# Hybrid attention and convolution layer on eight cores: first weights issued ahead of GpSimd's branch, first units in the order in which their data lands, attention in blocks of two steps, shifted copies inside SBUF

## What was changed

1. The tables `cf`, `cb` move from ScalarE's queue to GpSimd's. GpSimd issues them and the first weight panel before it branches on the half; for that `wring` is one tensor for both halves. ScalarE issues what is left of token group 0.
2. Token group 2 (`xl` 8 to 11) is gated by the second quarter of panel 1 in place of panel 2, and panel 2 by the landing of piece 9. The casts and sums of pieces 8 to 11 and the glu units are reordered: panel 2 comes after group 2 of panels 0 and 1.
3. Each convolution's shifted copies are 16 transfers from SBUF to SBUF (32 partitions each); the write to the scratch `usc` in HBM and the 4 loads from it go.
4. Attention goes in blocks of two steps: both `qk`, half of the block's pieces, `pv`, the other half, `pv`. `ET` has four buffers in place of three; masks are placed by step.

```diff
+def first_weights(eng, cfs, cbs, wring, sides, io):
     for out, src, name in ((cfs[:, 0:CF_N], io["cf"], 'cf'), (cbs, io["cb"], 'cb')):
         load = eng.dma_start(out=out, in_=src)
...
+    eng.wait_ge(sides[0][2].sem('x02'), 16)
+    for c in range(4):
+        load = eng.dma_start(out=wring[:, 1024 * c:1024 * (c + 1)], in_=io["wp"][0, :, 1024 * c:1024 * (c + 1)])
...
             @block.scalar
-                first_tables(eng, cfs, cbs, sides, io)
...
             @block.gpsimd
+                first_weights(eng, cfs, cbs, wring, sides, io)
                 both(eng, lambda s: gpsimd(eng, s[0], s[1], s[2], s[3], io))
```

```diff
         self.loaded.update((0, 1, 2))
-        add('w', 0, ('x02', 0), None)
         add('xl', 4, ('W01', 0))
         for i in range(5, 8):
             add('xl', i, None)
         add('w', 1, ('xs5', 5), None)
-        add('w', 2, None, None)
         for i in range(4):
             own_run(i)
-        add('xl', 8, ('W21', 2))
+        add('xl', 8, ('W11', 1))
         for i in range(9, 12):
             add('xl', i, None)
+        add('w', 2, ('xs1', 9), None)
...
         glu(1, 0)
         add('fac', 1)
+        own_run(8)
         glu_ev(0, 1)
         glu(1, 1)
+        own_run(9)
         glu_ev(1, 0)
-        glu(2, 0)
+        own_run(10)
         glu_ev(1, 1)
-        own_run(8)
-        glu(2, 1)
-        own_run(9)
-        glu_ev(2, 0)
-        own_run(10)
         own_run(11)
-        glu_ev(2, 1)
         glu(0, 2)
         add('cols', 2)
         glu(1, 2)
         add('fac', 2)
         glu_ev(0, 2)
-        add('shift', 0)
+        add('shift', 0, gnum[0, 2])
         add('wd', 0)
+        glu(2, 0)
+        glu_ev(1, 2)
+        glu(2, 1)
+        glu_ev(2, 0)
         glu(2, 2)
-        glu_ev(1, 2)
+        glu_ev(2, 1)
```

```diff
         elif what == 'shift':
...
-            w.wait_ge(*made('usc%d' % cc))
+            w.wait_ge(*made('gluU', n))
             for i in range(4):
-                eng.dma_start(out=M.u4[32 * i:32 * i + 32, :, 0:NU - 3], in_=v[:, :, i:i + NU - 3]).then_inc(*landed('u4', cc, i))
+                for j in range(4):
+                    eng.dma_start(out=M.u4[32 * i:32 * i + 32, j, 0:NU - 3],
+                                  in_=M.uT[32 * j:32 * j + 32, cc, i:i + NU - 3]).then_inc(*landed('u4', cc, i, j))
```

```diff
-        def stream():
-            qk(0)
-            qk(1)
-            for n in range(len(pairs)):
-                run_masks()
-                if n + 2 < len(pairs):
-                    qk(n + 2)
-                run_zlate()
-                pump()
-                yield
-                pv(n)
...
+        def block(n, pieces):
+            run_masks(n + 1)
+            for k in (n + 2, n + 3):
+                if k < len(pairs):
+                    qk(k)
+            first = len(pieces) // 2
...
+            for k, share in ((n, pieces[:first]), (n + 1, pieces[first:])):
+                run_zlate()
+                pump()
+                for piece in share:
+                    piece()
+                    spent('pe', 0.8)
+                    pump()
+                if k == n + 1:
+                    run_masks(n + 2)
+                pv(k)
...
-            if n >= 3:
-                w.wait_ge(*made('pv', n - 3))
-            eng.activation(out=M.ET[n % 3][:, :, 0:cols], ...
+            if n >= 4:
+                w.wait_ge(*made('pv', n - 4))
+            eng.activation(out=M.ET[n % 4][:, :, 0:cols], ...
```

More of the change, by code:

```diff
@@ L191, in skip, with memory @@
         return self
-def memory(nc, H, ps, mem, cfs, cbs, r1a):
+def memory(nc, H, ps, mem, cfs, cbs, wring, r1a):
     NO, NH, NU, NX, HALO, NT, NK = H.no, H.nh, H.nu, H.nx, H.halo, H.nt, H.nk
@@ L206, in memory @@
     hTx_a = sb("hTx", 16 * NX, BF16) if NX else None
-    wring = sb("wring", 16384, BF16)
     zoz_a = sb("zoz", NT * 1024, BF16)
@@ L291, in memory @@
     VA = [m.bf(NK * 260).rearrange("p (m h e) -> p m h e", m=NK, h=2) for k in range(2)]
-    ET = [m.bf(1024).rearrange("p (c n) -> p c n", c=2) for k in range(3)]
+    ET = [m.bf(1024).rearrange("p (c n) -> p c n", c=2) for k in range(4)]
     osb = [m.f32(128 * NT).rearrange("p (i n) -> p i n", i=NT) for k in range(4)]
@@ L390, in glu_ev @@
             add('glu_ev', cc, g, gnum[cc, g])
-        for i in range(4):
-            if i not in H.x0:
-                add('xl', i, None)
         self.loaded.update((0, 1, 2))
-        add('w', 0, ('x02', 0), None)
         add('xl', 4, ('W01', 0))
@@ L466, in next_conv @@
             if c + 1 < 8:
-                add('shift', c + 1)
+                add('shift', c + 1, gnum[c + 1, 2])
                 add('wd', c + 1)
@@ L622, in run_zlate, with run_masks @@
                     return
-        def run_masks():
-            while masks:
+        def run_masks(upto):
+            while masks and masks[0][0] <= upto:
                 add('mask', *masks.pop(0))
@@ L670, in finalize @@
                         lazy.append((h - 1, ready, 0.28, ('osc', x, i)))
-        def stream():
-            qk(0)
-            qk(1)
-            for n in range(len(pairs)):
-                run_masks()
-                if n + 2 < len(pairs):
-                    qk(n + 2)
+        def block(n, pieces):
[4 more added lines that the diff above has]
+            first = len(pieces) // 2
+            if not pairs[n][6] and len(pieces) % 2:
+                first += 1
+            for k, share in ((n, pieces[:first]), (n + 1, pieces[first:])):
                 run_zlate()
                 pump()
-                yield
-                pv(n)
[L683 to L686, removed]
+                for piece in share:
[5 more added lines that the diff above has]
+                pv(k)
+                if pairs[k][6] and pairs[k][1] == NS - 1 and pairs[k][0] + 2 < 8:
+                    add('load_head', pairs[k][0] + 2)
         def turns(h, ids):
@@ L709, in zc @@
             return [lambda c=c: piece(c) for c in range(4)]
-        att = stream()
+        assert len(pairs) % 8 == 0
         per = len(pairs) // 4
+        qk(0)
+        qk(1)
         for q in range(4):
@@ L735, in attention @@
                 fill.append(lambda: self.merge_panel(3))
[L736 to L743, removed]
-                    pump()
-                    done += 1
+            done, many = 0, per // 2
+            spread = many - (1 if H.fill[q][-1][0] == 'v' else 0)
+            for k in range(many):
+                upto = min(len(fill), int(round(len(fill) * (k + 1.0) / spread)))
+                block(per * q + 2 * k, fill[done:upto])
+                done = upto
             assert done == len(fill)
-        for _ in att:
-            raise AssertionError
         run_zlate(True)
@@ L847, in tiles_of, with x_piece @@
     return [c, c + 128, c + n - 128]
+def x_piece(io, base, c, n, q):
+    at = (base + c) * D + 512 * n * q
+    return io["xf"][at:at + 512 * n].rearrange("(p a n) -> p a n", p=128, a=4)
 def tensor(eng, H, M, book, plan, ps):
@@ L923, in tensor @@
             w.wait_ge(*made('wdg', cc))
-            w.wait_ge(*made('u4', cc, 3))
+            w.wait_ge(*made('u4', cc, 3, 3))
             for th, (c, n) in enumerate(H.fg):
@@ L1023, in tensor @@
                 for c in range(2):
-                    mm = eng.matmul(bank(4 + sub, 129, 256 * c), lhsT=M.ET[n % 3][:, c, o:o + 128], rhs=M.VA[slot][:, kt, hl, 0:129],
+                    mm = eng.matmul(bank(4 + sub, 129, 256 * c), lhsT=M.ET[n % 4][:, c, o:o + 128], rhs=M.VA[slot][:, kt, hl, 0:129],
                                     start=(begin and c == 0), stop=(end and c == 1))
@@ L1109, in scalar @@
     pairs = plan.pairs
+    for i in range(4):
+        if i not in H.x0:
+            eng.dma_start(out=M.xp[i], in_=x_piece(io, 0, *H.xg[0], i)).then_inc(*book.landed('xs%d' % i, i))
     for what, *a in plan.units:
@@ L1218, in scalar @@
             w.wait_ge(*made('qk', n))
-            if n >= 3:
-                w.wait_ge(*made('pv', n - 3))
-            eng.activation(out=M.ET[n % 3][:, :, 0:cols], in_=ps[:, 512 * pb:512 * pb + 1024].rearrange("p (c n) -> p c n", c=2)[:, :, 0:cols],
+            if n >= 4:
+                w.wait_ge(*made('pv', n - 4))
+            eng.activation(out=M.ET[n % 4][:, :, 0:cols], in_=ps[:, 512 * pb:512 * pb + 1024].rearrange("p (c n) -> p c n", c=2)[:, :, 0:cols],
                            func=AF.Exp, scale=0.125).then_inc(*done('exp', n))
@@ L1508, in vector @@
             n, k, o = a
-            ev = M.ET[n % 3][:, :, o:o + 128]
+            ev = M.ET[n % 4][:, :, o:o + 128]
             w.wait_ge(*made('exp', n))
@@ L1676, in first_x @@
         load.then_inc(sem, by)
-def first_tables(eng, cfs, cbs, sides, io):
+def first_weights(eng, cfs, cbs, wring, sides, io):
     for out, src, name in ((cfs[:, 0:CF_N], io["cf"], 'cf'), (cbs, io["cb"], 'cb')):
@@ L1683, in first_tables @@
             sem, by = s[2].landed(name)
+        load.then_inc(sem, by)
+    eng.wait_ge(sides[0][2].sem('x02'), 16)
+    for c in range(4):
```

(25 more changed lines are left out.)

## The program it belongs to

```python
h = rms_norm(x, norm_pre_w, 1e-6)                       # x: (4, 2048, 2048) float32
q, k, v, z_a, u_glu, z_c, ga, gc = split(h @ w_in)      # 1024 1024 1024 1024 2048 1024 2048 2048
q, k = partial_rotary(q), partial_rotary(k)             # 8 heads x 2 maps x 64, v: 8 heads x 128
o = (softmax(q1 k1) - lam * softmax(q2 k2)) @ v         # causal
y_attn = (rms_norm(o) * (1 - lam_init) * silu(z_a)) @ w_o_attn
u = u_glu + b_glu
u = u[:, :1024] * sigmoid(u[:, 1024:])                  # GLU
u = causal_depthwise_conv(u, w_dw) + b_dw               # 31 taps, 1024 channels
u = silu(layer_norm(u)) * silu(z_c)
y_conv = u @ w_pw2 + b_pw2
m = sigmoid(ga) * y_attn + sigmoid(gc) * y_conv
out = x + rms_norm(m @ w_out, norm_post_w)
```

## Baseline

| what | before |
|---|---|
| time, median of 3 | 1145.53 us (lowest 1145.5, highest 1252.03) |
| profiled execution: time, span of the slowest core | 1143.03 us, 1141.5 us (core 1) |
| spans, half 0 (cores 0, 2, 4, 6) | 1133.7, 1133.5, 1135.8, 1132.7 us |
| spans, half 1 (cores 1, 3, 5, 7) | 1141.5, 1136.0, 1135.4, 1141.1 us |
| busy on core 1 | PE 1077.3 us (94%), DVE 514.7 (45%), ACT 388.4 (34%), POOL 119.6 (10%) |
| PE busy in 0 to 60, 60 to 120, 120 to 300, 300 to 800, 800 to 1142 us (core 1) | 27.95, 50.54, 172.58, 491.91, 334.29 us |
| busy share of the 16 DMA engines in 0 to 15, 15 to 30, 30 to 45, 45 to 60 us (core 1) | 0.63, 0.87, 0.97, 1.06 |
| PE at line 911 (`glu`, 24 units of 32 matmuls) | 108.8 us |
| ScalarE at line 1221 (the exponential, one per attention step) | x192, 979 ns each |

### Its profile

One profiled execution on the slowest core, in us unless ns is written; L12 is line 12 of the kernel. 1 busy time (PEld: TensorE's weight loads), 2 busy tenths in 40 slices (PEclk: granted clock), 3 DMA queues, 4 the chain that ended last, 5 costly groups with the idle time before them and its releaser, 6 DMA issues.

```text
span 1141.5 us, 21831 instructions; the slowest of 8 cores (1132.7 to 1141.5 us)
## 1 busy us (share of the span) xinstructions
PE 1077.3 (94%) x8326; PEld 660.6 (58%) x8326; DVE 514.7 (45%) x1180; ACT 388.4 (34%) x567; POOL 119.6 (10%) x212
## 2 busy tenths in 40 slices
PE   1788998989999999999999999999999999999997
PEld 1565666855555577766766765545555555554443
DVE  3663564648765222336345355553333333331434
ACT  3432344542101014666666566721111111110211
POOL 0211101101100000011011012101110111000000
PEclk9898999999999999999999999999999999999999
DMA  7969786967653342022032144016447865446544
GB/s 177 195 162 169 167 189 141 194 139 169 137 109 76 77 109 38 29 42 62 28 64 33 35 90 88 5 34 111 60 77 124 148 118 88 94 71 185 148 148 147
DMA packets 54833, 121.93 MB, mean 107 GB/s; under 512 B 6080, under 2 KB 19648, under 8 KB 51648
## 3 DMA queue, kind: packets, MB, share of 16 engines
q0 software_dynamic: 27648, 62.93, 34.0%
q1 hardware_dynamic: 26496, 56.81, 16.5%
q10 hardware_dynamic: 576, 0.70, 0.2%
HBM read 168.05 MB, written 15.27 MB: 161 GB/s over the span
## 4 chain that ended last, share of the span: by engine, by line
PE 86%; DMA 6%; DVE 3%; issue 3%; ACT 1%; SPq 0%; POOL 0%; DVEq 0%; ACTq 0%; POOLq 0%
PE ps L1061 17%; PE ps L878 14%; PE ps L991 11%; PE ps L1100 8%; PE ps L1024 7%; PE ps L911 5%; PE ps L1004 5%; PE ps L1081 4%; PE ps L1068 4%; PE ps L948 4%; PE ps L1035 3%; DMA r<-xf 2%; PE ps L932 2%; DMA wring<-wp 2%; DMA r<-usc 1%
## 5 line engine op out<-in xcount | busy, mean ns | idle before, releaser
L1221 ACT ACTIVATE r<-ps 128x1024 bf16<-128x1024 f32 (+2 forms) x192 | 185.3, 979 | 104.1 <-PE ps L1004 104.1
L1061 PE MATMUL ps<-hTo,wring 128*128 128x448 bf16 x1024 | 198.9, 352 | 0.0
L1645 POOL DMA_DIRECT2D wring<-wp x176 | 93.7, 553 | 739.8 <-PE ps L1061 189.0
L1061 PEld LDWEIGHTS ps<-hTo,wring 128*128 128x128 bf16 x1024 | 100.2, 98 | 93.3
L1024 PE MATMUL ps<-r 128*128 128x129 bf16 x1456 | 114.3, 220 | 4.8 <-DVE r L1516 3.4
L911 PE MATMUL ps<-hTo,wring 128*128 128x320 bf16 (+1 forms) x768 | 108.8, 304 | 9.0 <-DVE r L1389 3.1
L1247 ACT ACTIVATE zoz<-zoz 128x448 f32<-128x448 f32 x64 | 36.7, 576 | 236.1 <-DVE zoz L1581 236.1
L1024 PEld LDWEIGHTS ps<-r 128*128 128x128 bf16 x1456 | 93.9, 97 | 25.8 <-issue 13.4
L911 PEld LDWEIGHTS ps<-hTo,wring 128*128 128x128 bf16 x768 | 76.2, 101 | 40.4 <-issue 13.1
L878 PE MATMUL ps<-hTo,wring 128*128 128x448 bf16 x512 | 98.3, 352 | 0.0
L1581 DVE TENSOR_TENSOR zoz<-ps,R 128x448 f32<-128x448 f32 x64 | 39.8, 624 | 101.2 <-PE ps L1061 100.5
(11 more groups left out here) (146 smaller groups left out, 1128.3 us busy)
## 6 DMA issues: line engine op xcount, KB each, us to landing
wring<-wp POOLq DMA_DIRECT2D x176, 256.0 KB, 7.2
hTx<-wop POOLq DMA_DIRECT2D x8, 1024.0 KB, 14.3
r<-usc SPq DMA_DIRECT2D x32, 231.2 KB, 8.3
hTo<-xr SPq DMA_DIRECT2D x7, 1024.0 KB, 7.2
r<-xf SPq DMA_DIRECT2D x7, 640.0 KB, 10.0
r<-xf SPq DMA_DIRECT2D x14, 320.0 KB, 4.2
rb<-xf SPq DMA_DIRECT2D x14, 320.0 KB, 4.5
r<-ks SPq DMA_DIRECT2D x8, 512.0 KB, 4.5
```

Of the source, the lines that this page charges most:

```text
L1061: mm = eng.matmul(bank(b0 + k, n), lhsT=wv[:, dc, cs], rhs=M.hTo[:, dc, H.halo + c0:H.halo + c0 + n], start=(dc == 0), stop=(dc == 15))
L1221: eng.activation(out=M.ET[n % 3][:, :, 0:cols], in_=ps[:, 512 * pb:512 * pb + 1024].rearrange("p (c n) -> p c n", c=2)[:, :, 0:cols], func ...
L1645: eng.dma_start(out=M.wring[:, 4096 * slot + 1024 * c:4096 * slot + 1024 * (c + 1)], in_=io["wp"][k, :, 1024 * c:1024 * (c + 1)]).then_inc ...
```

## On the chip

New time over old: 1.0077, so slower.

| what | before | after |
|---|---|---|
| time, median of 6 runs each | 1145.51 us (1143.24 to 1252.03) | 1164.19 us (1151.47 to 1256.9) |
| ratio of the undisturbed runs | | 1.0077, 95% interval 1.0049 to 1.0106 |
| profiled execution: time, span of the slowest core | 1143.03 us, 1141.5 us (core 1, half 1) | 1153.61 us, 1152.0 us (core 6, half 0) |
| spans, half 0 | 1133.7, 1133.5, 1135.8, 1132.7 us | 1151.1, 1148.1, 1147.9, 1152.0 us |
| spans, half 1 | 1141.5, 1136.0, 1135.4, 1141.1 us | 1133.2, 1132.4, 1130.6, 1136.5 us |

Several of the changed kernel's runs were disturbed by the chip's slower state, so its median stands above the ratio, which leaves them out. The kernel became 0.8% slower, and the two halves moved in opposite directions: half 1 gained 5.3 us in the mean of its four cores, half 0 lost 15.9 us and now ends last.

What follows compares the result with a forecast made beforehand. The prediction took TensorE, 94% busy, to bound the kernel, with gains only from its 64 us of idle time and attention's matmul changes. Start 6, copies 5 and attention 5 made 16 us off 1145.5: 1129.5 us, range 1114 to 1142.

Steps and rivals of the forecast that it cites:

- The start: Start of the kernel: earlier group 2 pieces and first panel, less two later glu units, gain some 6 us on either half.
- its first term: At the start, the largest wait was taken as that for token group 2's sums, 24.1 us at its longest.
- 15 us of earlier transfers: Group 2's pieces at the start: 10 to 11 us off for the order of loads and 4 for the branch.
- two units of 4.5 us: Two glu units that filled PE's time before the wait for group 2 now come after it, 4.5 us each.
- The 5.28 us in which GpSimd issued nothing: At the start, the first weight panel leaves without this 5.28 us in which GpSimd issued nothing.
- The copies: First convolution: its 5.0 us wait for the scratch goes, with one hop in place of two and two more units ahead.
- the term that later copies have time to land: Convolutions after the first: their copies have three glu units in which to land.
- The feared side: Convolutions on half 1: sixteen small copies outlast the 14 us between convolutions; eight waits of 4 us give back 32, ending at 1161 us.
- Attention: Attention blocks: two `qk` in a row save a change of tile shape, 5 us on half 1, about half on half 0.
- the estimate of 0.05 us a block: Attention: one change of tile shape saved in each block, estimated at 0.05 us, over 96 blocks on half 1.

## Looking back

### Why the prediction was wrong

The forecast was 1129.5 us, 6 us from the start, 5 from the convolution's copies, 5 from attention. Measured was a kernel 0.8% slower. The main cause is the reorder at the start on half 0: it moved two projection units of panel 2 from before the sums of token group 2 to behind them, out of a stretch in which TensorE otherwise waits. They are 10.5 us of work on half 0, and the sums hardly came earlier there (76.7 and 76.5 us). With the units and casts alone put back, half 0's first convolution came 8.2 us earlier (109.7 in place of 117.9 us); with the reorder alone added to the old kernel it came 8.4 us later. Half 0 had been 4.6 us ahead of half 1 (1133.9 and 1138.5 us, means); it lost 15.9 us and became the end.

- **The start, forecast as a gain of 6 us "on either half": this step failed, at its first term.** It took the longest wait for a group's sums, 24.1 us, for that of group 2, and put 15 us of earlier transfers against two units of 4.5 us. A table of waits adds up a line's waits and gives no place: those 24.1 us ran from the start of the span to the first matmul, over group 0. For group 2 TensorE had waited 2.33 us on core 1 and not at all on core 0, because panel 2's units filled the time. So there was next to nothing to gain: in two runs with the old order of units and casts, half 1's first convolution stood at 95.7 us with group 2 loaded early and at 95.2 with the old loads (attention, behind it, differed too). The two units that moved behind the sums were forecast at 4.5 us each, half 1's mean; on half 0 they are 5.2 us each and paid in full. From the matmul over the sums to the first convolution every profiled core of half 0 took 30.9 us with the old order of units and 41.4 to 41.5 with the new one. Against these 10.5 us stand 2.1 us by which the reorder alone brought the sums forward.
- **What sets group 2's sums.** The forecast took the whole of an earlier landing off the sums. On half 1 the pieces were asked for 13.4 us earlier (core 1), and the sums came from 71.7 to 65.4 us; with the old order of loads alone they went back to 72.5. On half 0 the pieces were asked for 5.6 us earlier (core 0, 37.64 in place of 43.28), and the sums did not move (76.7 and 76.5 us); the old order of loads left them at 76.8. The order on ScalarE and VectorE binds: the casts of group 2 stood behind the copy of group 1's factor (the scale of its tokens in the normalization), for which ScalarE idled 10.06 us on core 0 and 8.74 on core 1, with piece 9 already in SBUF. Four casts moved ahead of the factors brought half 0's sums and first convolution 6.5 us forward with the same loads, 3.5 us of it already at group 1's sums, and half 1's sums 4.0 us. The Trainium skill, in PSUM — Partial Sum Buffer, section "Engine vs sequencer instructions", says that the queues of ScalarE, VectorE and GpSimd are strictly first in, first out; the trace agrees for ScalarE, with the 10.06 us.
- **One core stood for both halves.** The 5.28 us in which GpSimd issued nothing was half 1's alone: its first panel left at 14.94 us, half 0's at 9.94. The early panel brought half 1's first unit from 25.6 to 22.9 us. Half 0's went from 24.5 to 26.4, as the last of SyncE's first six transfers for group 0 took 13.11 in place of 10.30 us on core 0, and VectorE's casts and sums follow it. Whether the tables on GpSimd's queue or ScalarE's load does that was not tried apart.
- **The copies, forecast as a gain of 5 us.** The first convolution's wait went, as forecast; it had been 5.0 us on core 1, 1.7 to 4.5 on the other cores of half 1 and nothing on half 0. What failed is the term that later copies have time to land: the seventh and the eighth convolution now wait 1.1 and 1.6 us on core 0, the seventh 2.5 us on core 1; neither core had waited there before. The stage from the first convolution to the projections became 2.1 to 2.2 us longer on both. With only the early panel, ScalarE's load and the copies left in the kernel, half 1 gained 6.4 us and half 0 lost 6.9, half of it in that stage, and the time did not change (ratio 0.9989). Of the copies and the early panel neither was tried alone. The feared side, 4 us for each of eight convolutions, did not come.
- **Attention, forecast as 5 us on half 1 and half of that on half 0.** Half 1 gained 5.3 us, but by two wrong sizes that cancel, which is luck. The grouping is worth three times the estimate of 0.05 us a block, which no row had given. PE's groups of the score matmuls (busy us, mean ns, idle before them), core 1 before:

```profile
L1004 PE MATMUL ps<-r 64*128 64x256 bf16 (+1 forms) x832 | 73.0, 260 | 0.6 <-ACT r L1221 0.6
```

and after:

```profile
L1008 PE MATMUL ps<-r 64*128 64x256 bf16 (+1 forms) x832 | 57.9, 258 | 2.4 <-ACT r L1229 2.4
```

  That is 15.1 us for 96 blocks, 0.16 us each; half 0's fell from 37.7 to 29.6 us in 52 blocks, the same each. What the forecast left out are the waits that the blocks bring. On core 1 those of `pv` rose from 4.8 to 13.8 us, 12.2 of them for VectorE's eviction of the accumulators (3.4 before). The old program gave a step that closes a group of queries a further share of the pieces before the next `pv`, and the blocks do not; that this is the reason was not tried apart. On core 0 the idle time before TensorE's groups in attention rose from 6.2 to 13.4 us: 2.9 us for a mask, and 4.1 for two copies of ScalarE, which stood behind both exponentials of a block. These 7.2 us are less than the 8.1 saved; but the clock fell as well, so that PE's busy time in the stretch sank by only 2.2 us on core 0 and 5.3 on core 2. The windows of core 0 after, 595 to 600, 615 to 620 and 620 to 625 us (busy time of PE, PEld, DVE, ACT, POOL with counts, granted clock, DMA share, GB/s):

```profile
595.00:600.00 5.00, 5.00 (x36) 3.34 (x35) 4.06 (x20) 1.41 (x2) 1.70 (x4) 0.50 1.09 226
...
615.00:620.00 5.00, 4.34 (x49) 2.96 (x47) 4.38 (x17) 3.09 (x5) 1.03 (x1) 1.00 0.01 3
620.00:625.00 5.00, 3.81 (x24) 2.28 (x24) 2.85 (x14) 1.53 (x4) 0.00 (x0) 0.66 0.00 0
```

  With attention put back alone half 0's stretch was 202.4 us on all four cores, as in the old kernel; with the blocks it was 204.4 to 207.5. On core 1 the busy time sank by 14.1 us and the idle time rose by 10.1.

The sum on half 0: +10.3 at the start (8.2 of it come back with the units and casts; the first unit alone starts 1.9 us later), +2.1 in the convolutions, +3.6 in attention, -0.1 after it, 15.9 us together. With the units and casts put back half 0 still ended last, at 1140.4 to 1144.8 us, and the kernel stayed 0.2% behind the old one (ratio 1.0023, 1.0005 to 1.0041). With the four casts ahead of the factors and the new order of the units it took 1146.07 us (ratio 1.0034). The moved casts together with the old order of the units were not tried.

### What to carry to other kernels

Before a wait is put into a sum, look it up in the timeline: a table of waits gives the longest one of a line and not where it stands, and a line that stands first in the program has the whole start in it. Where a producer's order is changed so that data lands earlier, check that its consumer's queue is free when it lands, and keep the units that fill the time until then. If the cores run two programs, put every term through both: a change that helps the slower half is paid out only until the other one ends last.

### What the runs showed of the hardware

- Two score matmul groups (64 rows each) in a row in place of two single ones between matmuls of 128 rows save 0.16 us of PE's time a block (15.1 us / 96 on half 1, 8.1 us / 52 on half 0). The Trainium skill, in TensorEngine Tiling (Array Packing), section "Key Properties", says that changing the tiling mode drains TensorE; the trace agrees in that fewer changes cost less, 0.16 us for the two that a block saves.
- The granted clock fell after waits inside attention. On all four cores of half 0 TensorE waited, in the changed kernel, 2.9 to 3.0 us for a mask, up to some 595 us, and in 595 to 600 us the clock was 0.50 (1.2 GHz in place of 2.4). Later waits of 2.24 and 1.83 us were followed on core 0 by means of 0.76 (605 to 610 us) and 0.66 (620 to 625 us), and on core 6 by 0.84 and 0.70. On cores 2 and 4 the same two waits left it at 1.00; their attention took 204.4 and 204.5 us, that of cores 0 and 6 207.4 and 207.5. What decides between the two is not shown. The old kernel, whose longest wait there was 1.32 us on core 0, kept 1.00 through its attention.
- The 16 copies of a convolution took a median of 0.59 us each to issue on SyncE and 3.9 us from issue to landing on core 0, so issuing them, 16 x 0.59 = 9.4 us, is longer than the transfer; the old four loads took a median of 0.43 us each to issue and 8.3 us to land. From the first issue to the last landing the copies of one convolution took 12.0 to 17.0 us on core 0, the four loads 7.8 to 13.3, without the write to the scratch ahead of them.
